# A decoder layer on one core: the order of work around the second and the third norm

## The chip, the cores and the metric

The kernel runs on one core of a Trainium2 chip. The time is that of one execution on the device in microseconds, 2417.82 as the median of three runs before the change. TensorE (PE in the rows) multiplies, VectorE (DVE), ScalarE (ACT) and GpSimd (POOL) do the elementwise work, SyncE (SP) issues the loads. Each engine works through its own instructions in order and waits on semaphores for the others.

## The reference

One layer on a sequence of 1024 tokens with 1024 channels, in float32. Three blocks are each preceded by an RMS norm with a shift and a scale, and add their result to h:

```python
u = modulate(rmsnorm(h, ffn1_norm[l]), sh1, sc1)
h = h + 0.5 * gt1[:, None, :] * swiglu(u, ffn1_w_in[l], ffn1_w_out[l])
u = modulate(rmsnorm(h, mix_norm[l]), sh2, sc2)
m = token_mixer(u, w_in[l], ...)
h = h + gt2[:, None, :] * m
u = modulate(rmsnorm(h, ffn2_norm[l]), sh3, sc3)
h = h + 0.5 * gt3[:, None, :] * swiglu(u, ffn2_w_in[l], ffn2_w_out[l])
return rmsnorm(h, final_norm)
```

Here `rmsnorm(x, g)` is `x * rsqrt(mean(x * x) + EPS) * g` over the channels, and `modulate(x, shift, scale)` is `x * (1 + scale) + shift`. The code counts the norms from 0: n = 1 is the second one (before the token mixer), n = 2 the third (before the second feed-forward).

## The kernel before

h lies in SBUF with its channels on the partitions: 8 tiles of 128 channels, each with 1024 tokens in two halves of 512. A norm so has 16 pieces of 128x512, called piece 0 to piece 15 here: piece 8 * half + tile. A matrix product is made in three matmuls of 128x128 by 128x512 from a high and a low part of each factor (`three`, L1895); so each normed piece and each weight has to be split in two.

A norm takes these steps for each piece, spread over four engines:

- **update j** (VectorE, L1519 in `residual`, L1396 in `out_residual`): the piece of h gets its last addition from PSUM.
- **square j** (ScalarE, L983) of that piece, and **add j** (GpSimd, L819), which sums the squares of a half tile by tile. The first tile of a half needs no add. Two buffers hold squares, so a square waits until the add two before it is done.
- **mean** (TensorE, L1904 in `mean_square`): a product with ones, which sums over the partitions, once for each half. It shows as two passes in the rows.
- **root** (ScalarE, L988 a logarithm and L991 an exponential): the reciprocal root `rstd` of a half.
- **piece j's first step** (VectorE, L1413): h times scale times rstd. Then the **high part** (ScalarE, L1013), and the **low part**, called lo j: for even tiles on VectorE (L1421), for odd ones on GpSimd (L827), where ScalarE first adds the shift to the piece (L1016). In the second norm four buffers hold the pieces between these steps, so piece j waits for lo (j - 4).

The numbers of pieces whose squares ScalarE makes ahead of a norm's first root stand in `FIRST_RSTD`; `first_root` makes these, the root, and the remaining squares, and `norm` (one for each engine) does the rest.

The second norm follows the first feed-forward. There `down` on TensorE makes the last products of h in 16 parts, in the order of the pieces, with the first half's mean in front of part 12; VectorE adds each to h (`residual`). Behind them VectorE starts the norm. TensorE goes on with `first_units` (L1906): the first weight column against the 8 tiles of the first half, with the second half's mean between tile 0 and tile 1, then the second weight column against the same tiles, and both again for the second half. A weight column is 1024 wide and split by GpSimd in two instructions (L777 and L780 here, L795 and L798 in the third norm).

The third norm follows the token mixer's last product, which leaves pieces 14 and 15 of h to be updated inside the norm. TensorE goes on with `classic` (L1953): weight column one (unit 0, bank ps4) against tiles 0 to 7 of the first half, weight column two (unit 1, ps6) against the same, and then the second half. The second half's mean stands behind tile 3 of column one. For each tile of column one TensorE waits for its low part, for column two for its split (`hs_ready`).

After the third norm VectorE and GpSimd make sums and differences of the normed pieces and split them (`token_sums`, `t_low`, L862 to L873 and L860), which the following products need.

All of this order is written out by hand in each engine's program. SyncE's queue loads the weights; after the second norm's last update it also copies h to memory (L705), and the loads of further weight columns (L580) stand behind that copy.

Of the kernel before, what the change touches and what calls it, by code (L numbers as in the profile page):

```python
# [15 lines left out]
KT = D // P  # L16
# [4 lines left out]
GROUPS = FT // 2  # L21
# [50 lines left out]
def build_program(nc, a, out):  # L72
    ctx = ExitStack()
    with ctx:
# [376 lines left out]
        SQUARES = [by_half, by_half, [(hf, k) for k in range(LATE) for hf in range(2)] +  # L451
                   [(hf, k) for hf in range(2) for k in range(LATE, KT)], by_half]

        FIRST_RSTD = [12, 12, 14, 12]

        def sq_count(n, hf, k):

# [272 lines left out]
        def _(pool):  # L730
# [98 lines left out]
            def norm(n):  # L829

                if n == 0:
                    adds(n)
                    classic_unit(0, 0)
                    classic_unit(0, 1)
                    lows(n, 0, (1, 3, 5, 7))
                elif n == 1:
                    straight(0, 1)
                    adds(n)
                    lows(n, 0, (1, 3))
                    straight(1, 1)  # L840
                    lows(n, 0, (5, 7))
                else:
                    adds(n, 0, 14)
                    classic_unit(1, 0)
                    lows(n, 0, (1, 3))
                    adds(n, 14, 15)
                    lows(n, 0, (5,))
                    adds(n, 15)
                    lows(n, 0, (7,))
                    classic_unit(1, 1)  # L850
                lows(n, 1, (1, 3, 5, 7))
                if n == 1:
                    straight(2, 1)
                else:
                    classic_unit(n // 2, 2)
# [107 lines left out]
        def _(act):  # L963
# [29 lines left out]
            def first_root(n, first=0):  # L993
                squares(n, first, FIRST_RSTD[n])
                root(n, 0)
                if n != 2:
                    squares(n, FIRST_RSTD[n], 2 * KT)

            def norm(n):

                for hf, k in by_half:
                    if n == 1 and (hf, k) == (0, 4):
                        root(n, 1)
                    if n == 2 and (hf, k) == (0, 4):
                        squares(n, 14, 15)
                    if n == 2 and (hf, k) == (1, 0):
                        squares(n, 15, 16)
                        root(n, 1)
                    j = piece(n, hf, k)
                    sh = mod[:, 3 * n * KT + k:3 * n * KT + k + 1]  # L1010
                    act.wait_ge(un_ready, j + 1)
                    un = un_place(n, hf, k)
                    nc.scalar.activation(u_place(n, hf, k)[0], un, ACT.Identity, bias=sh).then_inc(uhi_ready, 1)  # L1013
                    if k % 2:
                        act.wait_ge(uhi_ready, j + 1)
                        nc.scalar.activation(un, un, ACT.Identity, bias=sh).then_inc(un2_ready, 1)  # L1016
# [313 lines left out]
            for i in range(2 * TT):  # L1330
                t, k0 = i // 2, 4 * (i % 2)
# [20 lines left out]
            for i in range(2 * TT):  # L1352
                hf, kg, t = i // 8, i // 4 % 2, 4 * (i // 8) + i % 4
# [5 lines left out]
        def _(dve):  # L1359
# [40 lines left out]
            def norm(n):  # L1400

                dve.wait_ge(scale_ready, n + 1)
                for i in range(2 * KT + 1):
                    if n == 2 and i in (4, 8):
                        out_residual(KT - 2 if i == 4 else KT - 1, 1)
                    if i < 2 * KT:
                        hf, k = by_half[i]
                        j = piece(n, hf, k)
                        if k == 0:
                            dve.wait_ge(rstd_ready, 2 * n + hf + 1)  # L1410
                        if n == 1 and j >= 4:
                            dve.wait_ge(ulo_pool if k % 2 else ulo_dve, j // 2 - 1)
                        nc.vector.scalar_tensor_tensor(un_place(n, hf, k), h[:, k, half(hf)], scale_c[:, n, k:k + 1],  # L1413
                                                       rstd[n][hf], ALU.mult, ALU.mult).then_inc(un_ready, 1)
                    if i >= 1:
                        hf, k = by_half[i - 1]
                        if k % 2 == 0:
                            j = piece(n, hf, k)
                            dve.wait_ge(uhi_ready, j + 1)
                            hi, lo = u_place(n, hf, k)  # L1420
                            nc.vector.scalar_tensor_tensor(lo, un_place(n, hf, k),  # L1421
                                                           mod[:, 3 * n * KT + k:3 * n * KT + k + 1],
                                                           hi.bitcast(F32), ALU.add, ALU.subtract).then_inc(ulo_dve, 1)
# [84 lines left out]
                dve.wait_ge(tile_step, step(f, t, C01))  # L1508
                nc.vector.tensor_tensor(g1_b, g1_b, u2_b, ALU.mult).then_inc(tile_step, 1)

            def residual(f, g, last, piece_of):

                for i in range(2 * KT):
                    hf, m = ffn_place(g, i, last)
                    if i == DOWN - 1 or (i == 7 and not last):
                        dve.wait_ge(hs_used, down_hs(f, g) + (2 if i == 7 else 4))
                    else:
                        dve.wait_ge(out_done, out_count(f, g, i, last))
                    nc.vector.scalar_tensor_tensor(h[:, m, half(hf)], ps[4 + i % 4][:], gate_c[:, f, m:m + 1],  # L1519
                                                   h[:, m, half(hf)], ALU.mult, ALU.add).then_inc(acc_done, 1)  # L1520
                    if i % 3 == 2:
                        piece_of()

            def ffn(f):

                if f == 0:
                    chunk_out(2)
                    dve.wait_ge(mod_ready, 3)
                    nc.vector.tensor_scalar(gate_c[:, 0, :], mod[:, 2 * KT:3 * KT], 0.5, None,
                                            ALU.mult).then_inc(gate_ready, 1)  # L1530
                    dve.wait_ge(gate_ready, 1)
                token_sums(f)
                classic(f)

                def body(g, sums=False, m=None):

                    left = iter(range(2 * KT if m is not None else 0))

                    def piece_of():
                        q = next(left, None)  # L1540
                        if q is not None:
                            ada_piece(m, q)
                    b = group_hs(f, g)
                    fast_tile(f, 2 * g, b, piece_of, g + 1 if sums else None)
                    residual(f, g - 1, False, piece_of)
                    for hf in range(2):
                        low(f, 2 * g, 0, hf)
                    fast_tile(f, 2 * g + 1, b + 11, piece_of)
                    for hf in range(2):
                        low(f, 2 * g + 1, 1, hf)  # L1550
                    for q in range(2 * KT):
                        piece_of()
                first = 2
                if f == 0:
                    body(1, False, 3)
                    first = N_MOD - 2
                    with dve.Fori(2, first) as g:
                        body(g, True, g + 2)
                    body(first, True)
                    first += 1  # L1560
                else:
                    body(1)
                with dve.Fori(first, GROUPS) as g:
                    body(g)
                if f == 0:
                    scale(1, "mix_norm")
                    scale(2, "ffn2_norm")
                    nc.vector.tensor_scalar(gate_c[:, 1, :], mod[:, 8 * KT:9 * KT], 0.5, None, ALU.mult)
                residual(f, GROUPS - 1, True, lambda: None)

            def low_part(out_, x, hi, done):
                nc.vector.tensor_tensor(out_, x, hi.bitcast(F32), ALU.subtract).then_inc(done, 1)  # L1572
# [321 lines left out]
        def _(pe):  # L1894
# [58 lines left out]
            def classic(f, t):  # L1953

                n = 2 * f
                for hf in ((0, 1), (1, 0))[t]:
                    for i in range(2):
# [4 lines left out]
                        for k in range(KT):  # L1962
                            if t == 0 and i == 0:
                                j = piece(n, hf, k)
                                pe.wait_ge(ulo_pool if k % 2 else ulo_dve, j // 2 + 1)
                            hi, lo = block_of(hf, k // 4)
                            mm = three(ps[4 - 4 * t + 2 * i + hf][:],
                                       (w_hi[:, unit % SLOTS, tile(k)], w_lo[:, unit % SLOTS, tile(k)]),
                                       (hi[:, k % 4, :], lo[:, k % 4, :]), k == 0, k == KT - 1)
                            if (t, hf, i, k) == (0, 0, 0, 3) and n == 2:  # L1970
                                mean_square(n, 1)
                            if f == 0 and (t, hf, i) == (0, 0, 0) and k >= 2:
                                chunk_piece(2, k - 2)
# [458 lines left out]
            for i in range(2 * TT):  # L2432
                t, k0 = i // 2, 4 * (i % 2)
# [50 lines left out]
```

## Time and profile before

| what | us |
|---|---|
| median of three runs | 2417.82 (2416.65 to 2418.54) |
| profiled execution | 2411.93 |
| its span, first to last instruction | 2410.2 |
| TensorE busy in it | 2314.6 (96%) |
| VectorE, ScalarE, GpSimd busy | 1159.7, 532.5, 1405.9 |
| second norm: end of the feed-forward's products to the low part of piece 15 | 803.3 to 834.5 |
| third norm: update of piece 7 to the low part of piece 15 | 1680.9 to 1718.9 |

All times in rows count from the span's start. A busy TensorE is not a TensorE at its peak, because matmuls overlap and its clock has two levels: a matmul of 512 columns shows about 0.39 us at 2.4 GHz (granted clock 1.00) and 0.63 at 1.2 GHz (0.50). A wait is told by "idle before" and the instruction that ended it.

### The profile page before, as it was taken

What the parts mean: (1) busy time and instruction counts of PE and PEld (TensorE: products, weight loads), DVE (VectorE), ACT (ScalarE), POOL (GpSimd) and SP (SyncE); (2) the same over time, 40 slices, a digit from 0 to 9 for tenths busy, and PEclk for the clock granted to TensorE, in tenths of its full rate; (3) what the DMA queues carried; (4) which work ended last, traced back from release to release, by engine and by line L of the source; (5) the groups of instructions that cost most, each with busy time, mean ns of one, the idle gap of its engine ahead of it and who ended that gap; (6) DMA issues with size and microseconds to landing.
All of it is one profiled execution on the core that took longest, in us unless ns stands there. A gap on an engine that the chain in (4) does not pass through costs nothing.

```text
span 2410.2 us, 30563 instructions
## 1 busy us (share of the span) xinstructions
PE 2314.6 (96%) x10833; PEld 1889.1 (78%) x10833; DVE 1159.7 (48%) x2011; ACT 532.5 (22%) x1003; POOL 1405.9 (58%) x1294
## 2 busy tenths in 40 slices
PE   8999999999999899989989899999889999999998
PEld 8878888888887687767777788888668888888886
DVE  0446676764444615746566402141854444444445
ACT  3320101111111522444555401021411111111114
POOL 6288778888777732231112233335787777777774
PEclk6599999999999899999999999999999999999999
DMA  7213333331112211011011013111111111111112
GB/s 266 67 44 123 112 114 115 116 117 52 53 52 70 100 50 27 2 27 34 11 35 36 27 53 114 53 44 35 35 35 53 52 52 52 52 52 52 52 52 79
DMA packets 173207, 154.85 MB, mean 64 GB/s; under 512 B 5311, under 2 KB 149826, under 8 KB 172866
## 3 DMA queue, kind: packets, MB, share of 16 engines
q1 hardware_dynamic: 173122, 153.71, 20.9%
q8 instruction: 54, 0.88, 0.2%
q14 instruction: 31, 0.25, 0.0%
HBM read 145.30 MB, written 8.39 MB: 64 GB/s over the span
## 4 chain that ended last, share of the span: by engine, by line
PE 80%; DVE 8%; ACT 5%; POOL 4%; issue 3%; DMA 0%; SPq 0%; DVEq 0%; ACTq 0%; POOLq 0%
PE ps L1991 30%; PE ps L2041 20%; PE ps L1948 11%; PE ps L1898 11%; PE ps L1926 3%; DVE h L1696 1%; ACT rar L1090 1%; ACT h L1226 1%; PE ps L2168 1%; DVE h L1719 1%; DVE rar L1572 1%; POOL t L860 1%; POOL w_lo L808 1%; PE ps L2153 1%; DVE nmx L1704 0%
## 5 line engine op out<-in xcount | busy, mean ns | idle before, releaser
L808 POOL TENSOR_TENSOR w_lo<-w_raw,w_hi 128x512 fp32r<-128x512 f32 x328 | 446.9, 1362 | 27.3
L2041 PE MATMUL ps<-hid,w_hi 128*128 128x512 f32 x1408 | 437.3, 392 | 4.6 <-DVE hid L1455 2.8
L1991 PE MATMUL ps<-t,w_hi 128*128 128x512 f32 x1280 | 397.0, 391 | 0.6 <-POOL w_lo L808 0.5
L806 POOL TENSOR_SCALAR w_hi<-w_raw 128x512 fp32r<-128x512 f32 x328 | 235.0, 717 | 227.7 <-PE ps L2041 129.0
L777 POOL TENSOR_SCALAR w_hi<-w_raw 128x1024 fp32r<-128x1024 f32 x57 | 62.0, 1087 | 512.7 <-PE ps L1898 321.0
L1519 DVE SCALAR_TENSOR_TENSOR h<-ps,gate_c,h 128x512 f32<-128x512 f32 x352 | 261.6, 749 | 167.0 <-PE ps L2041 166.7
L2041 PEld LDWEIGHTS ps<-hid,w_hi 128*128 128x128 f32 x1408 | 264.1, 188 | 64.2 <-issue 6.9
L1991 PEld LDWEIGHTS ps<-t,w_hi 128*128 128x128 f32 x1280 | 240.5, 188 | 53.2 <-issue 1.6
L2041 PE MATMUL ps<-hid,w_lo 128*128 128x512 f32 x704 | 276.2, 392 | 0.0
L1991 PE MATMUL ps<-t,w_lo 128*128 128x512 f32 x640 | 251.0, 392 | 0.0
L1991 PE MATMUL ps<-b_low,w_hi 128*128 128x512 f32 x640 | 203.3, 399 | 13.7 <-DVE bufs L1466 12.6
L1898 PE MATMUL ps<-u_hi,w_hi 128*128 128x512 f32 x384 | 162.8, 424 | 18.0 <-DVE rar L1572 9.5
L1071 ACT ACTIVATE bufs<-bufs 128x512 f32<-128x512 f32 x80 | 50.6, 633 | 552.1 <-DVE bufs L1497 350.8
L1027 ACT ACTIVATE hid<-bufs 128x512 fp32r<-128x512 f32 x88 | 53.0, 629 | 523.3 <-PE ps L2041 456.1
L2041 PEld LDWEIGHTS ps<-hid,w_lo 128*128 128x128 f32 x704 | 132.2, 188 | 29.8
L1898 PE MATMUL ps<-u_lo,w_hi 128*128 128x512 f32 x384 | 155.3, 404 | 0.0
L1898 PE MATMUL ps<-u_hi,w_lo 128*128 128x512 f32 x384 | 155.1, 404 | 0.0
L1991 PEld LDWEIGHTS ps<-b_low,w_hi 128*128 128x128 f32 x640 | 121.3, 191 | 42.4 <-DVE bufs L1466 13.5
L780 POOL TENSOR_TENSOR w_lo<-w_raw,w_hi 128x1024 fp32r<-128x1024 f32 x57 | 141.7, 2486 | 4.8
L1991 PEld LDWEIGHTS ps<-t,w_lo 128*128 128x128 f32 x640 | 120.3, 188 | 27.3
L1991 PE MATMUL ps<-b_low,w_lo 128*128 128x512 f32 x320 | 127.3, 398 | 0.0
L1948 PE MATMUL ps<-u_hi,w_hi 128*128 128x512 f32 x400 | 124.8, 393 | 0.2 <-DVE u_lo L1572 0.2
(241 smaller groups left out, 3967.2 us busy)
## 6 DMA issues: line engine op xcount, KB each, us to landing
w_raw<-in_ffn_w_in SPq DMA_DIRECT2D x88, 512.0 KB, 3.9
ada_half<-in_w_ada SPq DMA_DIRECT2D x96, 256.0 KB, 2.7
w_raw<-in_ffn_w_out SPq DMA_DIRECT2D x44, 512.0 KB, 3.5
w_raw<-in_w_in SPq DMA_DIRECT2D x41, 512.0 KB, 3.8
ada_full<-in_w_ada SPq DMA_DIRECT2D x24, 512.0 KB, 4.5
x_tile<-in_x SPq DMA_DIRECT2D x8, 512.0 KB, 5.0
h_dram<-h SPq DMA_DIRECT2D x1, 4096.0 KB, 12.0
h<-h_dram SPq DMA_DIRECT2D x1, 4096.0 KB, 12.4
```

What stands on the lines that cost most here:

```text
L777: nc.gpsimd.tensor_scalar(w_hi[:, slot, :], w_raw[:, slot, :], 1.0, 0.0, ALU.mult, ALU.add).then_inc(w_high, 1)
L780: nc.gpsimd.tensor_tensor(w_lo[:, slot, :], w_raw[:, slot, :], w_hi[:, slot, :].bitcast(F32), ALU.subtract).then_inc(w_split, 1)
L806: nc.gpsimd.tensor_scalar(hi, src, 1.0, 0.0, ALU.mult, ALU.add).then_inc(hs_high, 1)
L808: nc.gpsimd.tensor_tensor(lo, src, hi.bitcast(F32), ALU.subtract).then_inc(hs_ready, 1)
L1027: nc.scalar.activation(hid_hi[:, jj, half(hf)], (g0_b, g1_b)[hf], ACT.Copy).then_inc(hhi_ready, 1)
L1071: nc.scalar.activation(g, g, ACT.Silu).then_inc(silu_ready, 1)
L1519: nc.vector.scalar_tensor_tensor(h[:, m, half(hf)], ps[4 + i % 4][:], gate_c[:, f, m:m + 1], h[:, m, half(hf)], ALU.mult, ALU.add).then_in ...
L1898: mm = nc.tensor.matmul(out_, w[i], x[j], start=(start and q == 0), stop=(stop and q == 2))
L1926: mm = nc.tensor.matmul(sum_cols(m)[:, j:j + 1], ada_full[:, k, tile(j)], c_act[:, k:k + 1], start=(k == 0 and j == 0), stop=(k == KT - 1) ...
L1948: mm = nc.tensor.matmul(ps[bank + hf][:], w[:, slot, c], u[:, hf, k, :], start=(k == 0 and u is u_hi and w is w_hi), stop=(k == KT - 1 and ...
L1991: mm = nc.tensor.matmul(ps[bank][:], w[i], x[:, k, :], start=(first and k == 0 and q == 0), stop=(k == 3 and q == 2), skip_group_check=True)
L2041: mm = nc.tensor.matmul(ps[4 + i % 4][:], w[:, r // 2, c], x[:, j, half(hf)], start=(j == 0 and q == 0), stop=(j == 1 and q == 2))
```

## The change

Two edits, in the order of instructions alone.

In the second norm, VectorE no longer makes the last four updates of h (pieces 12 to 15) before the norm: they stand between its first steps, ahead of pieces 1, 2, 3 and 4. ScalarE makes 11 squares instead of 12 before the first root, and the other five one by one ahead of the high parts of pieces 0 to 4; the second root stands ahead of the high part of piece 5 instead of piece 4. GpSimd puts lo1 behind add 12, lo3 behind add 14, and lo5 behind add 15, ahead of the split of the second weight column.

In the third norm, TensorE makes the second half's mean behind tile 3 of weight column two instead of tile 3 of column one.

```diff
-        FIRST_RSTD = [12, 12, 14, 12]
+        FIRST_RSTD = [12, 11, 14, 12]
...
                 elif n == 1:
                     straight(0, 1)
-                    adds(n)
-                    lows(n, 0, (1, 3))
+                    adds(n, 0, 13)
+                    lows(n, 0, (1,))
+                    adds(n, 13, 15)
+                    lows(n, 0, (3,))
+                    adds(n, 15)
+                    lows(n, 0, (5,))
                     straight(1, 1)
-                    lows(n, 0, (5, 7))
+                    lows(n, 0, (7,))
...
                 root(n, 0)
-                if n != 2:
+                if n not in (1, 2):
                     squares(n, FIRST_RSTD[n], 2 * KT)
...
                 for hf, k in by_half:
-                    if n == 1 and (hf, k) == (0, 4):
+                    if n == 1 and (hf, k) == (0, 5):
                         root(n, 1)
+                    if n == 1 and (hf, k) < (0, 5):
+                        squares(n, FIRST_RSTD[n] + k, FIRST_RSTD[n] + k + 1)
...
                 for i in range(2 * KT + 1):
+                    if n == 1 and 1 <= i <= 4:
+                        residual(0, GROUPS - 1, True, lambda: None, 11 + i, 12 + i)
...
-            def residual(f, g, last, piece_of):
-
-                for i in range(2 * KT):
+            def residual(f, g, last, piece_of, i0=0, i1=2 * KT):
+
+                for i in range(i0, i1):
...
-                residual(f, GROUPS - 1, True, lambda: None)
+                residual(f, GROUPS - 1, True, lambda: None, 0, 2 * KT if f else 12)
...
-                            if (t, hf, i, k) == (0, 0, 0, 3) and n == 2:
+                            if (t, hf, i, k) == (0, 0, 1, 3) and n == 2:
                                 mean_square(n, 1)
```

TensorE in the third norm, from tile 3 of weight column one (ps4) on, before:

```order
L1898 MATMUL ps4<-b_low,w_hi 128x512 [waits ulo_pool]
L1898 MATMUL ps4<-b_low,w_hi 128x512
L1898 MATMUL ps4<-b_low,w_lo 128x512
L1904 MATMUL ps3<-bufs,ones 128x512 [waits sq_used]
L1898 MATMUL ps4<-b_low,w_hi 128x512 [waits ulo_dve]
L1898 MATMUL ps4<-b_low,w_hi 128x512
L1898 MATMUL ps4<-b_low,w_lo 128x512
L1898 MATMUL ps4<-b_low,w_hi 128x512 [waits ulo_pool]
```

and after, from the start of weight column two (ps6) on:

```order
L1906 MATMUL ps6<-b_low,w_hi 128x512 [waits hs_ready]
L1906 MATMUL ps6<-b_low,w_hi 128x512
L1906 MATMUL ps6<-b_low,w_lo 128x512
L1906 MATMUL ps6<-b_low,w_hi 128x512 x2
L1906 MATMUL ps6<-b_low,w_lo 128x512
L1906 MATMUL ps6<-b_low,w_hi 128x512 x2
L1906 MATMUL ps6<-b_low,w_lo 128x512
L1906 MATMUL ps6<-b_low,w_hi 128x512 x2
L1906 MATMUL ps6<-b_low,w_lo 128x512
L1912 MATMUL ps3<-bufs,ones 128x512 [waits sq_used]
```

The mean moved behind 24 more matmuls, and behind the wait for `hs_ready`, the split of column two.

GpSimd in the second norm, from the second half's adds on (L819 is an add; low parts write `u_lo`; `w_hi` and `w_lo` are the split of column two), before:

```order
L819 TENSOR_TENSOR far<-far 128x512 [waits sq_used,sq_ready] x6
L827 TENSOR_TENSOR u_lo<-far,u_hi 128x512 [waits un2_ready] x2
L777 TENSOR_SCALAR w_hi<-w_raw 128x1024 [waits hs_used,w_loaded1]
L780 TENSOR_TENSOR w_lo<-w_raw,w_hi 128x1024 [waits w_high]
L827 TENSOR_TENSOR u_lo<-far,u_hi 128x512 [waits un2_ready] x6
```

and after:

```order
L819 TENSOR_TENSOR far<-far 128x512 [waits sq_used,sq_ready] x3
L827 TENSOR_TENSOR u_lo<-far,u_hi 128x512 [waits un2_ready]
L819 TENSOR_TENSOR far<-far 128x512 [waits sq_used,sq_ready] x2
L827 TENSOR_TENSOR u_lo<-far,u_hi 128x512 [waits un2_ready]
L819 TENSOR_TENSOR far<-far 128x512 [waits sq_used,sq_ready]
L827 TENSOR_TENSOR u_lo<-far,u_hi 128x512 [waits un2_ready]
L777 TENSOR_SCALAR w_hi<-w_raw 128x1024 [waits hs_used,w_loaded1]
L780 TENSOR_TENSOR w_lo<-w_raw,w_hi 128x1024 [waits w_high]
L827 TENSOR_TENSOR u_lo<-far,u_hi 128x512 [waits un2_ready] x5
```

Three low parts moved among and ahead of the adds, and the split of column two behind lo5.

VectorE in the second norm, from the last updates (writes `h`) on, after the change; before, the four updates stood together ahead of the first `far` row:

```order
L1421 SCALAR_TENSOR_TENSOR far<-h,scale_c,far 128x512 [waits ulo_dve,rstd_ready,scale_ready]
L1527 SCALAR_TENSOR_TENSOR h<-ps,gate_c,h 128x512 [waits out_done]
L1421 SCALAR_TENSOR_TENSOR far<-h,scale_c,far 128x512 [waits ulo_pool]
L1429 SCALAR_TENSOR_TENSOR u_lo<-far,mod,u_hi 128x512 [waits uhi_ready]
L1527 SCALAR_TENSOR_TENSOR h<-ps,gate_c,h 128x512 [waits out_done]
L1421 SCALAR_TENSOR_TENSOR far<-h,scale_c,far 128x512 [waits ulo_dve]
L1527 SCALAR_TENSOR_TENSOR h<-ps,gate_c,h 128x512 [waits out_done]
```

Each update now stands between two steps of the norm.

## Rows read from the trace of the kernel before

**Rows 1.** The page's chain that ended last, shares of the span by engine.

```profile
PE 80%; DVE 8%; ACT 5%; POOL 4%; issue 3%; DMA 0%; SPq 0%; DVEq 0%; ACTq 0%; POOLq 0%
```

**Rows 2.** Timeline, TensorE, second norm: start us, us, engine line op [idle before <-releaser].

```profile
796.74 1.02 PE L1904 MATMUL ps<-far,ones 128*128 128x512 f32 x2
...
807.86 0.77 PE L1898 MATMUL ps<-u_hi,w_hi 128*128 128x512 f32 x1 [4.59 <-DVE u_lo L1421]
...
809.28 1.91 PE L1904 MATMUL ps<-far,ones 128*128 128x512 f32 x2
...
816.71 0.80 PE L1898 MATMUL ps<-u_hi,w_hi 128*128 128x512 f32 x1 [2.72 <-DVE u_lo L1421]
...
822.39 0.79 PE L1898 MATMUL ps<-u_hi,w_hi 128*128 128x512 f32 x1 [0.81 <-POOL u_lo L827]
```

**Rows 3.** Timeline, ScalarE, second norm: square 11 and the first root's logarithm.

```profile
797.72 0.63 ACT L983 ACTIVATE far<-h 128x512 f32<-128x512 f32 x1 [0.74 <-DVE h L1519]
798.26 0.67 ACT L988 ACTIVATE far<-ps,eps_c 128x512 f32<-128x512 f32 x1
```

**Rows 4.** VectorE, second norm: last update; all L1413 (min/median/max ns); lo4.

```profile
803.30 0.75 DVE L1519 SCALAR_TENSOR_TENSOR h<-ps,gate_c,h 128x512 f32<-128x512 f32 x1 [0.62 <-PE ps L2041]
...
L1413 DVE SCALAR_TENSOR_TENSOR far<-h,scale_c,far x16: 737/746/1812, 804.0 to 830.9; 128x512 f32<-128x512 f32 x16
...
813.83 2.83 DVE L1421 SCALAR_TENSOR_TENSOR u_lo<-far,mod,u_hi 128x512 fp32r<-128x512 f32 x1
```

**Rows 5.** Timeline, GpSimd, second norm: last four adds, split of column two.

```profile
800.67 5.83 POOL L819 TENSOR_TENSOR far<-far 128x512 f32<-128x512 f32 x4 [0.55 <-ACT far L983]
...
811.88 1.49 POOL L777 TENSOR_SCALAR w_hi<-w_raw 128x1024 fp32r<-128x1024 f32 x1
813.45 2.65 POOL L780 TENSOR_TENSOR w_lo<-w_raw,w_hi 128x1024 fp32r<-128x1024 f32 x1
```

**Rows 6.** Chain of waits after tile 7: start us, us, what.

```profile
822.39 19.23 PE ps L1898 x75
```

**Rows 7.** Timeline, TensorE, third norm: the mean, tiles at half and at full clock.

```profile
1701.54 2.08 PE L1904 MATMUL ps<-bufs,ones 128*128 128x512 f32 x2 [6.11 <-POOL bufs L819]
...
1704.69 1.05 PE L1898 MATMUL ps<-b_low,w_hi 128*128 128x512 f32 x2
...
1705.97 1.05 PE L1898 MATMUL ps<-b_low,w_hi 128*128 128x512 f32 x2
...
1708.49 0.62 PE L1898 MATMUL ps<-b_low,w_hi 128*128 128x512 f32 x2
...
1709.18 0.62 PE L1898 MATMUL ps<-b_low,w_hi 128*128 128x512 f32 x2
```

**Rows 8.** Timeline, GpSimd, third norm: add of piece 15, lo7, split of column two.

```profile
1700.22 1.26 POOL L819 TENSOR_TENSOR bufs<-bufs 128x512 f32<-128x512 f32 x1 [1.95 <-ACT bufs L983]
1701.44 1.27 POOL L827 TENSOR_TENSOR b_low<-unf,b_low 128x512 fp32r<-128x512 f32 x1
1702.67 1.05 POOL L795 TENSOR_SCALAR w_hi<-w_raw 128x1024 fp32r<-128x1024 f32 x1
1703.87 2.38 POOL L798 TENSOR_TENSOR w_lo<-w_raw,w_hi 128x1024 fp32r<-128x1024 f32 x1
```

**Rows 9.** Chain of waits behind the third norm's second mean: start us, us, what.

```profile
1705.03 1.77 DVE unf L1413
...
1717.57 1.29 POOL b L827
...
1763.72 1.29 POOL w_lo L808
1765.01 0.14 issue
1765.15 11.26 PE ps L1991 x48
```

**Rows 10.** Timeline, TensorE: its longest idle time after the third norm.

```profile
1756.52 1.22 PE L1991 MATMUL ps<-b_low,w_hi 128*128 128x512 f32 x2 [9.17 <-DVE bufs L1466]
```

**Rows 11.** Stretches: us, PE, PEld, DVE, ACT, POOL busy (x), PEclk, DMA share, GB/s.

```profile
1706.00:1708.00 2.00, 2.00 (x8) 1.62 (x7) 1.87 (x3) 1.17 (x2) 0.24 (x1) 0.77 0.20 59
```

## Prediction, made before the changed kernel was run

> **What bounds the kernel now.** I read the page's chain first, to see which engine sets the time: TensorE holds 80% of the chain that ended last, VectorE, ScalarE and GpSimd 17% together [rows 1]. The change adds no arithmetic; it can only act where TensorE waits around the second and the third norm. So I took the timeline of each engine there, and then the chain of waits, to see whether a delay is passed on.
>
> Second norm. TensorE ends the first feed-forward at 803.3, idles 4.59, runs tile 0 of the first weight column at 807.86 and the second half's mean at 809.28 without waiting, idles again before 816.71 and last for tile 7 at 822.39, whose low part comes from GpSimd [rows 2]. From there it runs on without a wait [rows 6]. What counts is therefore when the low part of piece 7 (lo7) is ready: 822.3.
>
> Third norm. TensorE starts its last mean at 1701.54, after 6.11 of idle [rows 7]. What follows is one chain: root, piece 8 to piece 15, GpSimd's lo15 at 1717.57, then GpSimd's splits and token sums up to 1765.15, where TensorE gets its next weights [rows 9]. TensorE's own work is not late there: it had stood idle for 9.17 before 1756.52 [rows 10]. What counts is when the third norm's second root is ready.
>
> **Part 2, the third norm (the larger term).** The mean now stands behind tiles 4 to 7 of column one and tiles 0 to 3 of column two. Three costs lie ahead of it.
> (a) Column two needs its split. GpSimd makes it behind the last add (1700.22) and lo7 (1701.44), at 1702.67 and 1703.87, ready at 1703.87 + 2.38 = 1706.25 [rows 8]. Nothing of that moves. The mean, ready to run at 1701.54, is now queued on TensorE behind an instruction that waits for 1706.25; ScalarE stands in the root, VectorE at piece 8, GpSimd at lo9 behind it. Those 4.7 us are cost in full.
> (b) Four tiles of three matmuls. A tile takes 1705.97 - 1704.69 = 1.28 at 1.2 GHz and 1709.18 - 1708.49 = 0.69 at 2.4 GHz [rows 7]: 5.1 or 2.8. I take 5.1: TensorE will have worked in short pieces with idle time between them since 1695.4, and before, such a gap left it at half clock until after 1706, 4.5 to 6.5 us into its work [rows 11]. The mean starts at 1711.4 (bound: 1709.0).
> (c) The mean's passes: 2.08 at half clock [rows 7], 1.02 at full [rows 2]. With the clock returning near there, they end at about 1712, between 1710.0 and 1713.5. Before: 1701.54 + 2.08 = 1703.6. So the root comes 8.3 later (6.4 to 9.9).
> One thing is given back. Piece 8's first step took 1.77, as GpSimd was splitting column two [rows 8, 9]; later it meets an idle GpSimd and takes its unblocked 0.74 [rows 4]. Minus 1.0. **Part 2: +7.3 (5.4 to 8.9).** The tiles that TensorE now does while it waits buy nothing, as it idled 9.17 later on.
> The Trainium skill (TensorE: Matmul & The Clock Gate, Part 1) says that the throttled clock is the default and that activity lifts it. That speaks against a change that splits a wait into short ones ahead of the mean; the clock of 0.77 between 1706 and 1708 agrees [rows 11]. By it (b) is 5.1, without it 2.8.
>
> **Part 1, the second norm.** Square 11 now comes behind the first root. The mean ends at 796.74 + 1.02 = 797.76 [rows 2], but the log waited for square 11, 797.72 + 0.63 [rows 3]. Gain about 0.4: the root ends at 799.2 and piece 0 starts there, not at 804, behind four updates [rows 3, 4]. lo0 should be ready near 803.6, and TensorE runs tile 0 some 4 us earlier. But behind it stands the second half's mean, which waits for all 15 adds, and those get slower:
> - VectorE's norm steps read two tensors of SBUF, and so do GpSimd's adds and low parts. L1413 takes 0.74 alone and up to 1.81 when GpSimd works; L1421 took 2.83 beside the split; the update, with one input in PSUM, keeps 0.75 [rows 4].
> - Square j can only follow update j, which stands between pieces. So from 799.9 on GpSimd does add 11, add 12, lo1, add 13, add 14, lo3, add 15 with exactly one VectorE step (piece 1, lo0, piece 2, piece 3, lo2, piece 4) between any two. Six such pairs at 1.81 and a last add at 1.3 (1.26 unblocked [rows 8]) are 12.2: the adds end at 812.1. Before they ended at 800.67 + 5.83 = 806.5 [rows 5], ahead of the mean.
> - So TensorE waits from 804.3 to 812.1, and the mean runs 2.8 later than 809.28. ScalarE, in order, holds the high part of piece 5 behind that second root: root done 812.6 + 2.8 = 815.4, high part and shifted piece to 816.9, lo5 to 818.4.
> - GpSimd's split of column two now stands behind lo5. It took 811.88 to 816.10, 4.2 with its blocks [rows 5]: it ends at 822.6, and lo7 at about 824.2. Tile 7 starts 2.0 later than 822.39. TensorE has by then idled for over 4 us, so its clock is back to half: before it was at half for 3.8 us from 822.39; I add 0.5 for a somewhat longer stretch.
> **Part 1: +2.5.** From 822.39 the chain is TensorE alone [rows 6], so this is passed on. Bounds: if the two engines did not hold each other up, GpSimd's seven operations take 7 x 1.3 = 9.1, the mean runs as before, lo5 ends at 815.3, the split at 818.8, lo7 at 820.1: -2.2. If the half clock lasts as long as it did from 816.71 [rows 2], some 9.5 us, and lo7 comes 3 later: +6.
> The Trainium skill (SBUF — State Buffer, Who interferes with whom) says that a VectorE instruction with two SBUF inputs contends with a GpSimd one that reads SBUF, and that whoever is first holds the ports for its whole instruction. The trace agrees (0.74 against 1.81 and 2.83). By it part 1 is +2.5, without it -2.2.
> At nothing I cost: the four updates, moved but not added, under GpSimd's adds (if uncovered, 4 x 0.75 = 3.0); and, on SP, the copy of h to memory and the loads of weight columns from the fourth on that are queued behind it, all released by the last update, now 809.5 or so instead of 804 (if uncovered, 5). The fourth column goes into the slot of the first, so GpSimd can't split it before TensorE has gone through both halves of that, some 30 us later; I read no earlier user.
>
> **Sum.** 2.5 + 7.3 = 9.8. The profiled execution took 2411.93 (span 2410.2), 5.9 under the median of 2417.82; I add to the median: 2427.6.
>
> **Rivals.**
> A. TensorE is the bound after the third norm and the late root is absorbed by its idle 9.17; part 1 stays: 2417.8 + 2.5 = 2420.3. For it: 9.17 > 7.3. Against: that idle time lies inside the chain that runs unbroken from lo15 to 1765.15 [rows 9]. 6%.
> B. The ports don't bind in the new order: -2.2 + 7.3 = 5.1, 2422.9. Against: [rows 4]. 6%.
> C. Not slower. TensorE's own work, not the root, ends last before 1765. Then only its start on column two counts, 1706.3 instead of 1708.49 - 0.69 = 1707.8 [rows 7], and the mean's 1.0 behind it: -0.5. With part 1 at -2.2 that gives -2.7, 2415.1. It decides from the point where TensorE gets to 1756 later than the chain does; it came there 9 us earlier [rows 10]. 4%.
> D. The change does not do what it says, the mean running as soon as its adds are done: not possible, TensorE works in order; if the clock stays full throughout, part 2 is 5.4 and the time 2425.7, inside my case.
>
> **Numbers.** My case has 84%, with 2421 (-2.2 + 5.4) to 2432.7 (+6 + 8.9). B lies inside, A and C outside. A measurement tells 0.2%, 4.8 us, from no change. Slower by more: my case and half of B, 87%; within: the other half, A and most of C, 12%; faster: the rest, 1%.
>
> **What would show it.** In the third norm: the mean near 1711 plus part 1's shift, TensorE idle before column two until the split ends, GpSimd and VectorE idle for about 8 us ahead of piece 8. In the second: piece 0 at 799.2, lo0 near 803.6, VectorE and GpSimd in strict turns, add 15 ending near 812, the mean right behind it, lo7 near 824. It is wrong if the adds end by 809, if the split of column two is ready before 1706, or if the token sums start as early after the norm as before.

## The result, and the profile after

The changed kernel takes 2428.36 us (median of 7, 2424.4 to 2435.5) against 2418.22 before on the same chips (median of 7): +10.1, a ratio of 1.0044 with a 95% interval of 1.0033 to 1.0056. The forecast was 2427.6. The profiled execution is one of the longer ones, 2433.41 with a span of 2431.7, 21.5 over before's; so it has to be read stretch by stretch.

The page's chain still shows TensorE with 80%; VectorE has 7% instead of 8% [rows 1]:

```profile
PE 80%; DVE 7%; ACT 5%; POOL 4%; issue 3%; DMA 0%; SPq 0%; DVEq 0%; ACTq 0%; POOLq 0%
```

The 21.5 us split as follows, by the start times of TensorE's rows in both traces (differences of starts; "next products" is the row where TensorE takes up the weights that GpSimd splits after the third norm, 1765.15 in [rows 9], and 1786.84 after):

| stretch | before | after | difference |
|---|---|---|---|
| start to the second norm's first mean | 796.74 | 801.49 | +4.8 |
| from there to the end of the first two weight columns | 44.81 | 46.71 | +1.9 |
| from there to the third norm's first mean (token mixer) | 839.11 | 846.73 | +7.6 |
| from there to the next products | 84.49 | 91.91 | +7.4 |
| from there to the end of the span | 645.05 | 644.86 | -0.2 |

The first stretch lies ahead of the change and the third runs unchanged code behind the second norm. Both vary from trace to trace: over the twelve traces of this case, one for each kernel, the first takes 796.7 to 803.3 and the third 838.6 to 850.5. The change acts in the second and the fourth line, 1.9 + 7.4 = 9.3, close to the measured 10.1.

**Second norm.** Timeline of TensorE after the change (start us, us, then the instruction, and in brackets idle time and what ended it), to be held against [rows 2]; the rows are the first mean, tile 0, the second mean and tile 7:

```profile
801.49 1.02 PE L1912 MATMUL ps<-far,ones 128*128 128x512 f32 x2
...
808.31 0.47 PE L1906 MATMUL ps<-u_hi,w_hi 128*128 128x512 f32 x1 [0.29 <-DVE u_lo L1429]
...
816.13 2.07 PE L1912 MATMUL ps<-far,ones 128*128 128x512 f32 x2 [6.88 <-POOL far L819]
...
828.25 0.79 PE L1906 MATMUL ps<-u_hi,w_hi 128*128 128x512 f32 x1 [4.21 <-POOL u_lo L827]
```

Tile 0 starts with 0.29 of idle instead of 4.59, as meant, but the mean behind it now waits 6.88 for GpSimd's adds, and tile 7 another 4.21. Measured from the first mean the second mean comes at 14.64 instead of 12.54 and tile 7 at 26.76 instead of 25.65. From tile 7 to the end of the columns it takes 19.95 instead of 19.16. So 1.1 of the 1.9 us is the late tile 7 and 0.8 comes behind it. VectorE and GpSimd in the same stretch (timelines, as [rows 4, 5]):

```profile
803.99 0.75 DVE L1421 SCALAR_TENSOR_TENSOR far<-h,scale_c,far 128x512 f32<-128x512 f32 x1 [1.55 <-ACT far L995]
804.65 0.75 DVE L1527 SCALAR_TENSOR_TENSOR h<-ps,gate_c,h 128x512 f32<-128x512 f32 x1
805.32 1.13 DVE L1421 SCALAR_TENSOR_TENSOR far<-h,scale_c,far 128x512 f32<-128x512 f32 x1
806.37 1.79 DVE L1429 SCALAR_TENSOR_TENSOR u_lo<-far,mod,u_hi 128x512 fp32r<-128x512 f32 x1
```

```profile
806.14 1.47 POOL L819 TENSOR_TENSOR far<-far 128x512 f32<-128x512 f32 x1 [0.24 <-ACT far L987]
...
814.62 1.45 POOL L819 TENSOR_TENSOR far<-far 128x512 f32<-128x512 f32 x1 [0.22 <-ACT far L987]
821.03 1.29 POOL L827 TENSOR_TENSOR u_lo<-far,u_hi 128x512 fp32r<-128x512 f32 x1 [4.96 <-ACT far L1022]
822.29 1.49 POOL L777 TENSOR_SCALAR w_hi<-w_raw 128x1024 fp32r<-128x1024 f32 x1
823.86 2.66 POOL L780 TENSOR_TENSOR w_lo<-w_raw,w_hi 128x1024 fp32r<-128x1024 f32 x1
826.48 1.71 POOL L827 TENSOR_TENSOR u_lo<-far,u_hi 128x512 fp32r<-128x512 f32 x1
```

The steps that read two tensors of SBUF take 1.13 and 1.79 beside GpSimd's work, the moved update 0.75. GpSimd then idles 4.96 between the last add and lo5, and only behind lo5 splits column two, with lo7 last: that is what tile 7 waits for.

**Third norm.** TensorE's timeline (against [rows 7]) and the granted clock around it (stretches: us, PE, PEld, DVE, ACT, POOL busy, PEclk, DMA, GB/s; against [rows 11]):

```profile
1717.03 0.74 PE L1906 MATMUL ps<-b_low,w_hi 128*128 128x512 f32 x2 [2.77 <-POOL b_low L827]
1720.53 1.22 PE L1906 MATMUL ps<-b_low,w_hi 128*128 128x512 f32 x2 [2.53 <-POOL w_lo L798]
1725.32 1.02 PE L1912 MATMUL ps<-bufs,ones 128*128 128x512 f32 x2
...
1778.22 1.22 PE L1999 MATMUL ps<-b_low,w_hi 128*128 128x512 f32 x2 [8.23 <-DVE bufs L1474]
```

```profile
1720.00:1722.00 2.00, 1.47 (x4) 1.20 (x5) 0.00 (x0) 0.00 (x0) 0.47 (x1) 0.50 0.11 22
1722.00:1724.00 2.00, 2.00 (x6) 1.63 (x5) 0.00 (x0) 0.00 (x0) 0.00 (x0) 0.50 0.81 240
1724.00:1726.00 2.00, 2.00 (x8) 1.39 (x7) 0.00 (x0) 0.00 (x0) 0.00 (x0) 0.82 0.00 0
```

Column two starts when its split is there, the four tiles take 1725.32 - 1720.53 = 4.79, mostly at half clock (0.50), and the mean comes 30.39 behind the first half's instead of 20.88. VectorE, ScalarE and GpSimd have nothing to do meanwhile: all three show 0.00 between 1722 and 1726. VectorE's row for pieces 8 and 9 before:

```profile
1705.03 2.42 DVE L1413 SCALAR_TENSOR_TENSOR unf<-h,scale_c,bufs 128x512 f32<-128x512 f32 x2 [5.55 <-ACT bufs L991]
```

and after, with the chain behind it (against [rows 9]):

```profile
1727.77 1.42 DVE L1421 SCALAR_TENSOR_TENSOR unf<-h,scale_c,bufs 128x512 f32<-128x512 f32 x2 [14.02 <-ACT bufs L995]
```

```profile
1739.26 1.29 POOL b L827
...
1785.42 1.28 POOL w_lo L808
1786.71 0.14 issue
1786.84 11.25 PE ps L1999 x48
```

From lo15 to the next products it is 47.58 in both traces (1786.84 - 1739.26 and 1765.15 - 1717.57 in [rows 9]): lo15's delay is passed on whole.

### The profile page after: what moved, and what is told of

Same layout as the page of the kernel before. It is cut to its first block, busy times and chain, and to the rows that moved or that the text cites. A ratio compares the mean times of both kernels' runs of the same rounds, so it can differ in the third digit from the quotient of the medians.

```text
span 2431.7 us, 30563 instructions
## 1 busy us (share of the span) xinstructions
PE 2325.3 (96%) x10833; PEld 1896.1 (78%) x10833; DVE 1161.0 (48%) x2011; ACT 532.5 (22%) x1003; POOL 1404.2 (58%) x1294
## 4 chain that ended last, share of the span: by engine, by line
PE 80%; DVE 7%; ACT 5%; POOL 4%; issue 3%; DMA 0%; SPq 0%; DVEq 0%; ACTq 0%; POOLq 0%
PE ps L1999 30%; PE ps L2049 19%; PE ps L1906 12%; PE ps L1956 11%; PE ps L1934 3%; DVE h L1704 1%; DVE h L1727 1%; ACT rar L1096 1%; ACT h L1232 1%; DVE rar L1580 1%; PE ps L2176 1%; POOL t L864 1%; POOL w_lo L808 1%; PE ps L2161 1%; DVE h L1897 0%
```

## The experiments

All differ from before or from the changed kernel by the lines shown. "Second only" and "third only" in the table stand for the kernels with one of the two edits, and the lines shown then come on top of that edit. Times are medians with the ratio to before and its 95% interval. The stretches in the table are again differences of TensorE's start times in each kernel's trace: A from the second norm's first to its second mean, T from its first mean to tile 7, B from its first mean to the end of the two columns, C from the third norm's first to its second mean, D from that first mean to the next products.

| kernel | us | ratio (95%) | A | T | B | C | D |
|---|---|---|---|---|---|---|---|
| before | 2418.22 | 1 | 12.54 | 25.65 | 44.81 | 20.88 | 84.49 |
| changed | 2428.36 | 1.0044 (1.0033 to 1.0056) | 14.64 | 26.76 | 46.71 | 30.39 | 91.91 |
| second norm's edit only | 2422.03 | 1.0019 (1.0006 to 1.0032) | 14.64 | 26.76 | 45.46 | 20.87 | 84.49 |
| third norm's edit only | 2427.50 | 1.0032 (1.0018 to 1.0047) | 12.52 | 25.62 | 45.05 | 30.57 | 92.13 |
| second only, split ahead of lo5 | 2417.76 | 0.9998 (0.9986 to 1.0009) | 14.65 | 22.99 | 41.99 | 20.89 | 84.52 |
| mean behind column one | 2419.11 | 1.0008 (0.9997 to 1.0020) | 11.93 | 25.63 | 44.51 | 22.90 | 84.84 |
| third only, split behind lo3 | 2425.60 | 1.0026 (1.0013 to 1.0038) | 12.52 | 25.63 | 44.70 | 31.04 | 92.53 |
| third norm's update early | 2416.42 | 0.9988 (0.9974 to 1.0003) | 11.94 | 25.66 | 44.52 | 18.33 | 83.42 |
| both better | 2417.37 | 0.9992 (0.9980 to 1.0005) | 14.65 | 22.96 | 41.95 | 18.32 | 83.06 |
| mean behind tile 6 | 2420.00 | 1.0002 (0.9990 to 1.0013) | 12.31 | 25.65 | 45.90 | 20.88 | 84.43 |
| second only, narrow adds | one run | | 12.04 | 24.17 | 44.20 | 20.88 | 84.48 |
| mean behind column two's tile 0 | one run | | 12.51 | 25.61 | 44.76 | 27.06 | 89.29 |

Where the second norm is before's, T lies between 25.61 and 25.66, but B between 44.5 and 45.9: the scatter comes behind tile 7. The timed runs of one kernel scatter more on these chips, by some 10 us; before's median in the longer comparisons was 2418.7 and 2419.3. The last two kernels ran once each, 2419.87 and 2432.99 against 2415.16 for before beside them, and are used for their traces alone.

### One edit at a time

The second norm's edit alone is the changed kernel with this line back:

```diff
-                            if (t, hf, i, k) == (0, 0, 1, 3) and n == 2:
+                            if (t, hf, i, k) == (0, 0, 0, 3) and n == 2:
```

> The second norm's edit alone; the third norm's mean stays behind tile 3 of column one. Theory: the adds end about 5 us later than before, counted from the first half's mean, the second root with them, and lo7 behind a late split of column two. From the first half's mean to the end of the two weight columns it takes 2 us more than before (1.9 in the changed kernel's trace), and the whole kernel 2 to 5 us, about 2421, since TensorE then also falls back to half clock. Rival (the third norm carries the whole loss, the second norm's edit is hidden or wins a little): within 1 us of before, 2417 to 2419. The third norm must look as before: 6.1 us of idle time ahead of its last mean.

The third norm's edit alone is before with the same line the other way:

> The third norm's edit alone; the second norm is as before. Theory: +7.4 us, about 2425.5, with the mean some 10 us later than before within the third norm and GpSimd idle for 10 us ahead of lo9. Rival (TensorE's idle time of 9.2 us after the third norm absorbs the late root, and the loss comes from the second norm): within 1.5 us of before. If both edits are independent, the two single edits add up to the changed kernel's +10.

C and D of the third norm's edit (30.57, 92.13) are those of the changed kernel to about 0.2, and A and T are the same in the second norm's edit as in the changed kernel. The time is lost in the third norm first (+8.8 in the medians, +7.6 in D) and in the second norm to a smaller part (+3.3; the interval of the ratio gives 1.4 to 7.7). There tile 7 is 1.1 late in both traces, against a scatter of 0.05. B is only 0.65 over before's with the single edit, where 2 had been expected, and 1.9 over it in the changed kernel. The difference lies behind tile 7, where the matmuls ran at half clock for 2.7 us in the one trace and 5.3 in the other. This part took 20.25 in a kernel with before's second norm (mean behind tile 6), longer than the 19.95 of the changed kernel, so it isn't shown that the change causes any of it. Together 12.1 against 10.1 measured for both, which the intervals allow. The rival that TensorE's 9.2 us of idle time absorb the late root falls.

### The second norm: the split's place, and the ports

```diff
                     adds(n, 15)
-                    lows(n, 0, (5,))
                     straight(1, 1)
-                    lows(n, 0, (7,))
+                    lows(n, 0, (5, 7))
```

> The second norm's edit alone, but with GpSimd's split of weight column two ahead of lo5 instead of behind it; the third norm as before. In the changed kernel GpSimd is idle for 5 us between add 15 and lo5 while ScalarE stands in the root. Theory: the place of the split is what makes lo7 late. The split (4.2 us) then runs in that idle time, lo7 comes 4 us earlier than with the second norm's edit alone and 2 us earlier than before, and the kernel takes 1.5 to 3 us less than before, about 2416. Rival (the late second root alone makes lo7 late, the split only fills time): lo7 as in the edit alone, and the time as there, about 2421.

These lines are the difference from the kernel with the second norm's edit alone. GpSimd's timeline shows the split in what was idle time, with lo5 (the last row) and lo7 behind it:

```profile
814.46 1.45 POOL L819 TENSOR_TENSOR far<-far 128x512 f32<-128x512 f32 x1 [0.22 <-ACT far L986]
815.88 1.49 POOL L777 TENSOR_SCALAR w_hi<-w_raw 128x1024 fp32r<-128x1024 f32 x1
817.45 2.70 POOL L780 TENSOR_TENSOR w_lo<-w_raw,w_hi 128x1024 fp32r<-128x1024 f32 x1
820.88 1.62 POOL L827 TENSOR_TENSOR u_lo<-far,u_hi 128x512 fp32r<-128x512 f32 x1 [0.73 <-ACT far L1021]
```

The second mean is as late as with the edit alone (A 14.65), yet tile 7 starts at 22.99, 3.8 earlier than with the edit alone and 2.7 earlier than before, and B is 41.99, 2.8 less than before. So the late second root does not make the second norm's edit a loss by itself; it takes the split behind lo5. In the time of the whole kernel no gain over before is shown (0.9986 to 1.0009), where 1.5 to 3 us were expected.

```diff
-                    nc.gpsimd.tensor_tensor(rstd[n][hf], rstd[n][hf], sq_b[n][c % 2], ALU.add).then_inc(sq_used, 1)
+                    w = slice(0, 16 if n == 1 and hf == 1 else HALF)
+                    nc.gpsimd.tensor_tensor(rstd[n][hf][:, w], rstd[n][hf][:, w], sq_b[n][c % 2][:, w],
+                                            ALU.add).then_inc(sq_used, 1)
```

> The second norm's edit alone, with the second half's seven adds narrowed from 512 to 16 columns, so the second half's mean is wrong in the other columns; all waits stay. Theory (VectorE and GpSimd hold each other up): with GpSimd's adds nearly gone VectorE's steps on pieces 1 to 4 take 0.74 instead of 1.1, only lo1 and lo3 still block, add 15 follows the last square directly, and the mean comes 11 to 12 us after the first half's instead of 14.6. Rival (the pace is set by the semaphores between VectorE, ScalarE and GpSimd in the new order, not by the ports): the steps keep 1.1 and the mean comes at 14 or later.

This kernel too has the second norm's edit alone, and it leaves out all but 16 columns of the second half's sums. VectorE's timeline:

```profile
804.45 0.74 DVE L1423 SCALAR_TENSOR_TENSOR far<-h,scale_c,far 128x512 f32<-128x512 f32 x1
805.11 0.75 DVE L1431 SCALAR_TENSOR_TENSOR u_lo<-far,mod,u_hi 128x512 fp32r<-128x512 f32 x1
...
807.75 1.11 DVE L1423 SCALAR_TENSOR_TENSOR far<-h,scale_c,far 128x512 f32<-128x512 f32 x1
```

Piece 1's step takes 0.74 instead of 1.13 and lo0 0.75 instead of 1.79; piece 3's still 1.11, beside lo1. A falls from 14.64 to 12.04, the late end of what was expected. Of the 2.6, GpSimd's own shorter adds are a part, which this kernel cannot take apart from the blocking; that the steps of VectorE, whose instructions did not change, shrink shows that GpSimd's adds had held them up. Tile 7 starts at 24.17, 1.5 earlier than before, with the split still behind lo5: the loss takes both, the late adds and the late split.

### The third norm: where the mean's 9.7 us come from

Three places of the mean between before's and the changed kernel's, each one number in the same line: behind tile 6 of column one, behind its tile 7, and behind tile 0 of column two.

```diff
-                            if (t, hf, i, k) == (0, 0, 0, 3) and n == 2:
+                            if (t, hf, i, k) == (0, 0, 0, 6) and n == 2:
...
+                            if (t, hf, i, k) == (0, 0, 0, 7) and n == 2:
...
+                            if (t, hf, i, k) == (0, 0, 1, 0) and n == 2:
```

> Before, with the third norm's last mean behind tile 6 of weight column one instead of tile 3. TensorE then does nine more matmuls in its idle time and the mean still starts when add 15 is done. Theory: matmuls in that idle time buy nothing, since the root's time decides: the mean as before (20.9 us after the first half's), the next products within 0.5 us of before, the kernel within 1 us. Rival (TensorE's work is what ends last): 2 us less, nine matmuls of 0.23.

> Before, with the third norm's last mean behind tile 7 of weight column one instead of tile 3, so ahead of column two and of the wait for its split. Theory: the mean waits for lo7 (1702.7 in before's trace) and three matmuls at half clock (1.3 us), starts at about 1704.0 instead of 1701.5, and the kernel takes 2.5 us more (2 to 3). Against the edit alone this leaves the wait for the split and 12 matmuls, 7.4 - 2.5 = 4.9 us. Rival (any place of the mean costs the same, as what hurts is TensorE running matmuls at half clock before it): 7 us more.

> Before, with the third norm's last mean behind tile 0 of weight column two: it waits for the split of column two, but has 3 matmuls of that column ahead of it instead of 12. Theory: of the 9.7 us by which the third norm's edit delays the mean, 4.7 are the wait for the split and the rest the 12 matmuls at half clock. So here the mean comes 20.9 + 4.7 + 1.3 = 26.9 us after the first half's, against 22.9 behind tile 7 of column one and 30.5 behind tile 3 of column two, and the next products start 3.5 to 4 us later than before (84.8 after that mean). Rival (the matmuls cost nothing as the split is the only cost): the mean as in the edit, 30.

TensorE's rows for column two's first instruction and the mean in the last of these:

```profile
1722.23 1.22 PE L1898 MATMUL ps<-b_low,w_hi 128*128 128x512 f32 x2 [1.85 <-POOL w_lo L798]
1723.25 0.63 PE L1898 MATMUL ps<-b_low,w_lo 128*128 128x512 f32 x1
1723.68 1.71 PE L1904 MATMUL ps<-bufs,ones 128*128 128x512 f32 x2
```

C is a staircase: 20.88 behind tile 3 and behind tile 6, 22.90 behind tile 7 (+2.0, the wait for lo7 and tile 7's own matmuls), 27.06 behind column two's tile 0 (+4.2: 2.7 until the split is ready and 1.45 for one tile), 30.57 behind its tile 3 (+3.5, nine matmuls that start 0.39 apart, between the 1.28 / 3 = 0.43 of half clock and the 0.69 / 3 = 0.23 of full clock [rows 7], so mostly at 1.2 GHz). The mean in the last was expected at 26.9. The nine matmuls done in idle time behind tile 6 bought nothing (D 84.43 against 84.49), which ends the rival that TensorE's own work sets the time.

D does not follow C one to one, and two expectations missed on it. Behind tile 7 the mean costs 2.0 in C but only 0.35 in D, and +0.4 in the median, where 2 to 3 us were expected: pieces 8 and 9 then no longer meet GpSimd's split of column two and take 1.41 together instead of 2.42. Behind column two's tile 0 the next products come 4.8 later than before, where 3.5 to 4 were expected. (The 84.8 of that expectation counts to an earlier row, 81.0 in before's trace; to that row it measured 85.93.)

```diff
                     lows(n, 0, (1, 3))
+                    classic_unit(1, 1)
                     adds(n, 14, 15)
...
                     lows(n, 0, (7,))
-                    classic_unit(1, 1)
```

> The third norm's edit alone (mean behind tile 3 of column two), with GpSimd's split of column two moved ahead, from behind lo7 to behind lo3, so that column two is ready before lo7. Theory: the wait for the split is one of three costs. Without it TensorE starts column two right behind tile 7, about 1704 in before's time, and the mean is 2.1 us earlier than in the third norm's edit alone: 7.5 us later than before after the first half's mean instead of 9.7, and the next products start 5 us later than before instead of 7.4. Rival (the split is not what TensorE waits for): mean and products as in the edit alone.

This missed. The lines are those on top of the third norm's edit. Column two no longer waits for its split, but C is 31.04 instead of 28.4, no better than 30.57, and D is 8.0 over before's instead of 5. GpSimd's timeline shows why:

```profile
1700.31 1.49 POOL L795 TENSOR_SCALAR w_hi<-w_raw 128x1024 fp32r<-128x1024 f32 x1
1701.95 2.61 POOL L798 TENSOR_TENSOR w_lo<-w_raw,w_hi 128x1024 fp32r<-128x1024 f32 x1
1704.53 1.71 POOL L819 TENSOR_TENSOR bufs<-bufs 128x512 f32<-128x512 f32 x1
...
1711.79 1.26 POOL L827 TENSOR_TENSOR b_low<-unf,b_low 128x512 fp32r<-128x512 f32 x1
```

The split stands among VectorE's steps and ahead of add 14, and lo7 is ready 1711.79 + 1.26 - 1688.11 (that trace's first mean) = 24.9 behind the first mean, against 1702.71 - 1680.66 = 22.0 before [rows 8]. TensorE's tile 7 waits for it, idle for 2.21. The wait for the split was exchanged for a later lo7.

### An earlier root

```diff
-                    if n == 2 and i in (4, 8):
+                    if n == 2 and i in (4, 6):
...
+                    if n == 2 and (hf, k) == (0, 6):
+                        squares(n, 15, 16)
                     if n == 2 and (hf, k) == (1, 0):
-                        squares(n, 15, 16)
                         root(n, 1)
...
-                    adds(n, 14, 15)
-                    lows(n, 0, (5,))
-                    adds(n, 15)
-                    lows(n, 0, (7,))
+                    adds(n, 14)
+                    lows(n, 0, (5, 7))
```

> Before, with the last update of the third norm's pieces (15) two pieces earlier on VectorE, its square ahead of the high part of piece 6, and add 15 ahead of lo5. The mean stays behind tile 3 of column one. Theory (the time of the second root passes one to one to the next products): the mean comes 2 to 3 us earlier after the first half's mean (18.5 instead of 20.9), the next products 1.5 to 3 us earlier, and the kernel takes about 2 us less. Rival (TensorE's idle time of 9.2 us is slack, so that the root's time doesn't count up to there): mean earlier, products and kernel as before.

The mean comes 2.55 earlier as expected, but the next products only 1.1, where 1.5 to 3 were expected. The median is 2.8 us less, but its interval, 0.9974 to 1.0003, includes 1. VectorE's rows for pieces 8 and 9 and for lo8 show where the rest went:

```profile
1702.00 2.19 DVE L1412 SCALAR_TENSOR_TENSOR unf<-h,scale_c,bufs 128x512 f32<-128x512 f32 x2 [2.27 <-ACT bufs L989]
1704.12 2.84 DVE L1420 SCALAR_TENSOR_TENSOR t<-unf,mod,t 128x512 fp32r<-128x512 f32 x1
```

2.19 and 2.84 instead of the 1.42 and 0.75 of an idle GpSimd: they run into the split of column two.

> The second norm's edit with the split of column two ahead of lo5 (the second norm took 2.8 us less than before in that trace), together with the third norm's early last update. Theory: both add up, 4 to 5 us less than before, 0.2%. Rival (the two gains are within what the clock and the rest of the kernel vary, or one cancels the other): no less than before.

Both traces' gains are there (B 41.95, D 83.06: 2.9 and 1.4 less than before), but the measured time, 0.9980 to 1.0005, cannot be told from before, so the 4 to 5 us expected missed. In this kernel's profile the stretch from the next products to the end, almost all of it the second feed-forward, took 656.9 us against 644.8 to 645.7 in all others, in unchanged code. TensorE was busy throughout at a granted clock of 1.00 there, but started 430 matmuls in 100 us where before's trace has 438; what sets that is open.

## Why the prediction was right, and where it was not

- **Which stage loses, and by what (part 2, +7.3).** Right. D grew by 7.4. Its terms: column two started 1720.53 - 1694.93 = 25.60 behind the first mean, 4.7 behind the mean's old place of 20.88 (4.7 taken), the twelve matmuls took 4.79 (5.1 taken), and the mean's passes ended at full clock in 1.0. So the root came 1726.38 - 1694.93 = 31.45 behind the first mean against 1703.65 - 1680.66 = 22.99: +8.5 (8.3 taken). Pieces 8 and 9 took 1.42 together instead of 2.42: the 1.0 given back. One step of the sum was loose: a mean that starts at 1711.4 and takes at least 1.02 ends at 1712.4 and not at the 1711.9 that the 8.3 needs. Added up strictly, (a), (b) and (c) give 8.8, and part 2 7.8; the tiles' 0.3 less made the shorter figure the nearer one.
- **The delay is passed on whole.** Right for this change, 47.58 from lo15 in both. Between the root and lo15 it is not: the changed kernel got 1.0 back there, as taken, and where the root comes 2.55 earlier or 2.0 later, GpSimd's split of column two takes or gives about 1.5 us of it (the early update, the mean behind tile 7).
- **Part 1, +2.5.** The walk was right in its order and up to 0.8 late in its times: with the first mean laid on before's (4.75 taken off) the first root ends at 799.1 (forecast 799.2), the last add at 811.3 (812.1), the second root at 814.8 (815.4), the split at 821.8 (822.6) and lo7 at 823.4 (824.2). So tile 7 was 1.1 late instead of 2.0. The term for the clock, 0.5, was not borne out in its size: the part behind tile 7 was 0.8 longer than before in the changed kernel's trace (half clock from 828.25 to about 833.5, 5.3 us) and 0.5 shorter in the single edit's (2.7 us). What the traces show of the 2.5 is 0.65 and 1.9; the single edit's time, +3.3 in the median with 1.4 to 7.7, allows it. That the sum of 9.8 met the measured 10.1 within 0.3 us is in part luck: the interval of the ratio alone gives 8.0 to 13.5.
- **The terms at nothing.** The copy of h went out 13.1 us behind the first mean instead of 8.1, and nothing shows of it: the stretch behind the second norm took 838.9 with the second norm's edit alone and 839.1 before.
- **Rivals.** A (TensorE's idle time absorbs the root) fell with the third norm's edit alone; the idle time was 9.19 in that kernel and 8.23 in the changed one, against 9.17 before, so it moved along with the chain. B (the ports don't bind) fell with VectorE's steps of 1.13 and 1.79 and with the narrow adds, where they are 0.74 and 0.75. C (TensorE's work ends last) fell with the mean behind tile 6.
- **What was said of the signs to look for** was too small in one place: VectorE and GpSimd idle "for about 8 us" ahead of piece 8. VectorE's idle time was 14.0 and GpSimd's 10.3; about 8 is the growth over the 5.55 and 2.81 of before.
- **What was not foreseen**: that one profiled execution may lie 12 us from another in stretches the change does not touch (4.8 and 7.6 here). The two spans alone, 21.5 apart, would have suggested twice the loss.

## What to carry to other kernels

A reduction on an engine that works in order belongs ahead of everything that waits for something later than its own inputs: moved behind 24 matmuls it also inherited the wait for a weight split that the reduction did not need. When steps are interleaved to start a stage sooner, follow the last of the stage's inputs, not the first: here piece 0 came 4 us earlier and piece 7 a microsecond later, and it was the place of one 4 us split in the slower engine's queue that decided in the traces whether tile 7 came 1.1 us late or 2.7 early. Compare traces stretch by stretch from a common instruction, as whole spans carry scatter of unchanged code.

## What the runs showed of the hardware

- Two VectorE instructions of the same shape took 0.74 or 1.13 to 2.84 us by what GpSimd was doing at the time, and updates with an input in PSUM kept 0.75 throughout. The Trainium skill (SBUF — State Buffer, Who interferes with whom) says that a VectorE instruction with two SBUF inputs contends with a GpSimd instruction that reads SBUF. The kernel with narrow adds agrees, with 0.74 and 0.75 for the steps that met the shorter adds.
- In the changed kernel's third norm TensorE idled 2.77, ran one tile of three matmuls at a granted clock of 0.97 (1716 to 1718) and idled again, and from 1718 the clock was 0.50. It was still 0.50 between 1722 and 1724, with TensorE busy throughout, and 0.82 from there to 1726.
- The unchanged stretches ahead of the second norm and between the two norms differ by 6.5 and 12 us between traces, at the same instructions, and in one trace TensorE, busy and at a granted clock of 1.00, started 430 matmuls in 100 us instead of 438.
